# Masks of the last attention iteration by TensorE, gate weight copies one iteration earlier, phase and norm steps at other blocks

## The diff under test

- The gate weight copies (`gtb`) are issued in iteration 3 ahead of two `ffb` copies; two `ffb` copies move to iteration 4.
- In iteration 5 POOL's masks are left out. PE adds a mask tile MK (0 or -1e30) to the scores by products with the identity, and the score products go through the four heads within each half.
- The phase steps go from blocks 1 to 8 of iterations 0 and 1 to blocks 10 to 13, two q at a time; their sines go to blocks 1 and 3 of the next iteration.
- Norm steps 4 to 7 of the first half go two blocks later.
- Two waits of the kernel loads on POOL's queue are set to other counts.

```diff
--- before.py
+++ after.py
@@ -110,6 +110,8 @@
     RHO16 = fixed.take("RHO16", [128, 32], F32)[:, 0:16]
     TH16 = fixed.take("TH16", [128, 32], F32)[:, 0:16]
     A0 = fixed.word
+
+    MK = at("MK", 8256, [128, 2, 128], BF16)
     KP = ssmc[:, 0:17]
     CIDX = ssmc[:, 17:145]
 
@@ -243,7 +245,7 @@
     p_u, a_uev, p_ul, a_ul = sem("p_u"), sem("a_uev"), sem("p_ul"), sem("a_ul")
     g_zero, p_w1, a_w1, p_km, a_km, a_wd = (sem("g_zero"), sem("p_w1"), sem("a_w1"),
                                                     sem("p_km"), sem("a_km"), sem("a_wd"))
-    a_ec, g_hp0 = sem("a_ec"), sem("g_hp0")
+    a_ec, g_hp0, g_mk = sem("a_ec"), sem("g_hp0"), sem("g_mk")
     p_bu, p_y, a_gel, p_yt = sem("p_bu"), sem("p_y"), sem("a_gel"), sem("p_yt")
 
     p_glu, a_glu, v_ys = sem("p_glu"), sem("a_glu"), sem("v_ys")
@@ -376,12 +378,11 @@
             e.tensor_tensor(out=dst, in0=src, in1=dst, op=ALU.add).then_inc(v_acc, 1)
 
 
-    PHASE_STEPS = {(q // 2, 1 + 4 * (q % 2) + step): (q, step) for q in range(4) for step in range(4)}
-    PHASE_SINES = {(q // 2, 5 + 4 * (q % 2)): q for q in range(4)}
+    PHASE_STEPS = {(pair, 10 + step): [(2 * pair, step), (2 * pair + 1, step)] for pair in range(2) for step in range(4)}
+    PHASE_SINES = {(q // 2 + 1, 1 + 2 * (q % 2)): q for q in range(4)}
 
     def phases_step(e, it, bi):
-        if (it, bi) in PHASE_STEPS:
-            q, step = PHASE_STEPS[it, bi]
+        for q, step in PHASE_STEPS.get((it, bi), ()):
             if (q, step) == (1, 0):
                 for i in range(4):
                     e.wait_ge(d_uls[i], 32)
@@ -389,8 +390,8 @@
 
 
 
-    NORM_LN = {(2, 5): (0,), (2, 7): (1,), (2, 9): (2,), (2, 11): (3,), (2, 13): (4,), (2, 15): (5,), (3, 1): (6,),
-               (3, 3): (7,), (5, 5): (0,), (5, 7): (1,), (5, 9): (2,), (5, 11): (3,), (5, 13): (4,), (5, 15): (5,)}
+    NORM_LN = {(2, 5): (0,), (2, 7): (1,), (2, 9): (2,), (2, 11): (3,), (2, 15): (4,), (3, 1): (5,), (3, 3): (6,),
+               (3, 5): (7,), (5, 5): (0,), (5, 7): (1,), (5, 9): (2,), (5, 11): (3,), (5, 13): (4,), (5, 15): (5,)}
     NORM_MUL = NORM_LN
 
     def norm_mul(e, hq, m):
@@ -846,8 +847,21 @@
             e.wait_ge(g_q, done)
         if it or bi:
             e.wait_ge(a_exp, 16 * it + bi)
-        for hh in range(4):
-            for ki, kb in enumerate(key_blocks(it, bi)):
+        kbs = key_blocks(it, bi)
+        if it == 5:
+            if bi == 0:
+                e.wait_ge(g_mk, 3)
+            for ki, kb in enumerate(kbs):
+                osl = slice(ki * 128, (ki + 1) * 128)
+                for hh in range(4):
+                    e.matmul(PSALL[:, hh, osl], lhsT=ident[:], rhs=MK[:, ki + 2 - len(kbs), :], start=True, stop=False)
+                for half in range(2):
+                    for hh in range(4):
+                        ins = e.matmul(PSALL[:, hh, osl], lhsT=block_cols(Kg[1][32 * hh:32 * hh + 32, half, :], d, kb),
+                                       rhs=block_cols(Qg[1][32 * hh:32 * hh + 32, half, :], d, bi),
+                                       start=False, stop=(half == 1), tile_position=(32 * hh, 0))
+        for hh in range(4 if it < 5 else 0):
+            for ki, kb in enumerate(kbs):
                 for half in range(2):
                     ins = e.matmul(PSALL[:, hh, ki * 128:(ki + 1) * 128],
                                    lhsT=block_cols(Kg[it % 2][32 * hh:32 * hh + 32, half, :], d, kb),
@@ -859,7 +873,10 @@
         kbs = key_blocks(it, bi)
         if bi == 0:
             e.wait_ge(a_vev, 8 * (it + 1))
-        e.wait_ge(g_sel, n_masks[it, bi])
+        if it < 5:
+            e.wait_ge(g_sel, n_masks[it, bi])
+        else:
+            e.wait_ge(a_exp, 81 + bi)
         if it == 0 and bi == 0:
             e.wait_ge(g_vones, 2)
         if it == 0 and bi < 2:
@@ -1433,11 +1450,12 @@
                     e.dma_start(out=brb[:, lo:lo + 4, :], in_=src).then_inc(d_cb, 16)
             if it == 1:
                 e.dma_start(out=brb[:, 12:20, :], in_=w_out_d).then_inc(d_cb, 16)
-            for kk in {1: (0, 1, 2), 2: (3, 4, 5, 6), 3: (7, 8, 9, 10)}.get(it, ()):
+            if it == 3:
+                for n in range(0, 8, 2):
+                    e.dma_start(out=gtb[n:n + 2], in_=w_gate_d[n:n + 2]).then_inc(d_cg, 16)
+            for kk in {1: (0, 1, 2), 2: (3, 4, 5, 6), 3: (7, 8), 4: (9, 10)}.get(it, ()):
                 e.dma_start(out=ffb[kk], in_=w_ff_d[kk]).then_inc(d_cf, 16)
             if it == 4:
-                for n in range(0, 8, 2):
-                    e.dma_start(out=gtb[n:n + 2], in_=w_gate_d[n:n + 2]).then_inc(d_cg, 16)
                 e.dma_start(out=fdb, in_=w_fd_d[:, 14:22, :]).then_inc(d_cd, 16)
 
         for j in range(4):
@@ -1462,7 +1480,16 @@
             rope_add(e, 0, c)
         for it in range(6):
             for bi in range(16):
-                mask(e, it, bi)
+                if it < 5:
+                    mask(e, it, bi)
+                if (it, bi) == (4, 12):
+                    e.wait_ge(v_gen, V["turn", 3])
+                    e.memset(MK[:], 0.0).then_inc(g_mk, 1)
+                    e.wait_ge(g_mk, 1)
+                    for ki, sg in enumerate((-1, 1)):
+                        mv = MK[:, ki:ki + 1, :]
+                        e.affine_select(out=mv, in_=mv, pattern=[[0, 1], [sg, 128]], base=0, channel_multiplier=-sg,
+                                        compare_op=ALU.is_ge, fill=-1e30).then_inc(g_mk, 1)
                 if it == 5 and bi in (4, 8, 13):
                     load_kernels(e, (4, 8, 13).index(bi))
                 if it < 5:
@@ -1483,9 +1510,9 @@
 
     def load_kernels(e, q):
         if q == 0:
-            e.wait_ge(p_qk, 80)
+            e.wait_ge(p_qk, 85)
         elif q == 1:
-            e.wait_ge(p_pv, 80)
+            e.wait_ge(p_pv, 87)
         elif q == 2:
             e.wait_ge(v_gen, V["hp", 5])
         e.dma_start(out=SCB[q % 3][:], in_=mscr[q, :, 2:5, :]).then_inc(d_mb[q], 16)
```

## The program it belongs to

```python
proj = x @ w_in                        # q | k | v | ssm input | gate logits
scores = einsum("bnqrhd,bnkrhd->bnrhqk", q_blocks, k_blocks) / sqrt(64)
valid = (dist >= 0) & (dist <= back) & (key_sub >= 0)
scores = where(valid, scores, -1e30)
probs = softmax over keys; out = probs @ v
# S5: h_t = a_bar * h_(t-1) + b_bar u_t ; y = Re(C h) + D u
gates = sigmoid(gate_logits + b_gate)
mixed = gates[0] * y_attn + gates[1] * y_ssm
h = layer_norm(alpha * x + mixed @ w_out)
```

## The kernel as it stood

| what | value |
|---|---|
| median of 3 runs | 1251.24 us (1247.71 to 1251.73) |
| time of the profiled execution | 1254.63 us |
| its span, slowest core | 1253.1 us (cores: 1236.0 to 1253.1) |
| PE busy | 1157.6 us (92%) |
| DVE busy | 695.9 us (56%) |
| ACT busy | 396.9 us (32%) |
| POOL busy | 309.8 us (25%) |
| 260 to 280 us: PE, DVE busy; DMA share | 20.00, 18.82 us; 1.11 |
| 280 to 300 us: PE, DVE busy; DMA share | 17.38, 19.74 us; 0.96 |
| 440 to 455 us: PE, DVE busy; granted clock | 6.21, 3.18 us; 0.81 |
| 485 to 500 us: PE, DVE busy; granted clock | 11.25, 13.79 us; 0.93 |
| 500 to 520 us: PE, DVE busy; granted clock | 13.31, 18.58 us; 0.91 |

### Profiler output for the unedited kernel

The page is one execution under the profiler, slowest core; times in us unless marked ns, Lnnn a source line. Parts: engine busy times, 40 slices in busy tenths (PEclk is TensorE's granted clock), DMA queues, the critical chain, the costliest instruction groups (busy, mean ns, idle before and its releaser), DMA issues.

```text
span 1253.1 us, 20786 instructions; the slowest of 8 cores (1236.0 to 1253.1 us)
## 1 busy us (share of the span) xinstructions
PE 1157.6 (92%) x7496; PEld 595.2 (48%) x7496; DVE 695.9 (56%) x980; ACT 396.9 (32%) x532; POOL 309.8 (25%) x324
## 2 busy tenths in 40 slices
PE   4799889898999966779999999999999999999997
PEld 3564464555556533434444444444444444444443
DVE  5797957777776739955254646563621341153125
ACT  4562343334523234554225253341111111101110
POOL 4303634355454423303216163230000000000000
PEclk9899999999999978989999999999999999999999
DMA  9936989998696988668336338975274136226002
GB/s 158 195 101 154 120 149 124 133 147 105 93 99 93 112 179 268 212 247 280 108 101 218 113 133 238 256 245 176 84 255 165 50 131 223 101 67 235 35 18 84
DMA packets 53811, 188.21 MB, mean 150 GB/s; under 512 B 6256, under 2 KB 21360, under 8 KB 44400
## 3 DMA queue, kind: packets, MB, share of 16 engines
q1 hardware_dynamic: 40256, 120.78, 29.9%
q0 software_dynamic: 10288, 53.51, 29.0%
q10 hardware_dynamic: 3168, 12.58, 2.6%
HBM read 197.39 MB, written 58.18 MB: 204 GB/s over the span
## 4 chain that ended last, share of the span: by engine, by line
PE 75%; DMA 9%; DVE 7%; issue 4%; ACT 3%; POOL 1%; DVEq 0%; ACTq 0%; SPq 0%; POOLq 0%
PE ps L1145 24%; PE ps L1166 12%; PE ps L834 7%; PE ps L1070 7%; PE ps L885 6%; PE ps L1112 4%; DMA gtb<-w_gate 4%; PE ps L940 2%; PE ps L1085 2%; PE ps L1080 2%; PE ps L852 2%; DMA GH<-gtb 2%; DMA glog<-GS 2%; PE ps L871 2%; PE ps L1055 1%
## 5 line engine op out<-in xcount | busy, mean ns | idle before, releaser
L1145 PE MATMUL ps<-xT,WF 128*128 128x512 bf16 x1408 | 304.7, 379 | 0.0
L1145 PEld LDWEIGHTS ps<-xT,WF 128*128 128x128 bf16 x1408 | 137.7, 98 | 165.6
L834 PE MATMUL ps<-xT,WB 128*128 128x512 bf16 x768 | 180.0, 381 | 10.6 <-DVE RC L355 5.0
L753 DVE TENSOR_TENSOR AT<-ps,SG 128x512 bf16<-128x512 f32 x88 | 60.9, 692 | 208.9 <-PE ps L1145 204.2
L1166 PE MATMUL ps<-Wdn,AT 128*128 128x512 bf16 x704 | 152.6, 379 | 0.0
L1505 POOL TENSOR_SCALAR_AFFINE_SELECT PB<-PB 128x512 bf16<-128x512 bf16 x150 | 100.8, 691 | 135.3 <-ACT PB L1213 135.2
L1389 ACT ACTIVATE SG<-ps 128x512 f32<-128x512 f32 x88 | 52.6, 597 | 225.8 <-PE ps L1145 222.3
L1213 ACT ACTIVATE PB<-ps 128x1024 bf16<-128x1024 f32 (+1 forms) x96 | 80.1, 834 | 129.8 <-PE ps L852 128.3
L834 PEld LDWEIGHTS ps<-xT,WB 128*128 128x128 bf16 x768 | 70.7, 98 | 91.5 <-issue 19.7
L1166 PEld LDWEIGHTS ps<-Wdn,AT 128*128 128x128 bf16 x704 | 68.8, 98 | 83.1 <-issue 0.2
L885 PE MATMUL ps<-WB,xT 128*128 128x256 bf16 x768 | 99.2, 287 | 5.7 <-issue 3.4
(11 more groups left out here) (162 smaller groups left out, 1407.9 us busy)
## 6 DMA issues: line engine op xcount, KB each, us to landing
WF<-ffb SPq DMA_DIRECT2D x44, 1024.0 KB, 9.1
WG<-gtb SPq DMA_DIRECT2D x24, 512.0 KB, 4.3
ffb<-w_ff POOLq DMA_DIRECT2D x11, 1024.0 KB, 47.6
hscr<-HT ACTq DMA_DIRECT2D x16, 512.0 KB, 6.9
XJ<-hscr SPq DMA_DIRECT2D x16, 512.0 KB, 5.2
WB<-w_qkv POOLq DMA_DIRECT2D x5, 1536.0 KB, 14.4
out<-PRE SPq DMA_DIRECT2D x15, 512.0 KB, 2.7
XJ<-x POOLq DMA_DIRECT2D x12, 512.0 KB, 3.6
```

Of the source, the lines that this page charges most:

```text
L753: e.tensor_tensor(out=AT[:, f, :], in0=PS[1 + 2 * (f % 2)], in1=SG[:], op=ALU.mult).then_inc(v_at, 1)
L834: ins = e.matmul(PS[bank], lhsT=WB[it % 2][:, kt, off:off + 128], rhs=xT[:, kt, tc * 512:(tc + 1) * 512], start=(kt == 0), stop=(kt == NKT ...
L1145: ins = e.matmul(PS[2 * (f % 2) + which], lhsT=WF[kk % NWS][:, kt, which, (f % 2) * 128:(f % 2) * 128 + 128], rhs=xT[:, kt, qt * 512:(qt + ...
```

## Measured

The edit cost 2.2% of the run time.

| kernel | median us | ratio to the kernel before | 95% interval |
|---|---|---|---|
| before | 1250.76 | 1 | |
| changed | 1277.17 (1276.27 to 1279.11) | 1.0217 | 1.0196 to 1.0239 |

The changed kernel is slower by 26 us. The profiled execution has a span of 1276.2 us on its slowest core (cores: 1261.2 to 1276.2 us). Some executions of the experiments took 1330 us and more, with the cores of one die at a lower granted clock; they are left out of every ratio and median. Beside the experiments the kernel before had a median of 1251.9 us.

What follows compares the result with a forecast made beforehand. The prediction took TensorE to bound the kernel nearly everywhere. Its terms, -12 - 7 + 2 + 18 + 5 + 2 = +8 us, gave about 1260 us, range 1234 to 1278.

Steps and rivals of the forecast that it cites:

- The stop in iteration 2: First norm product waits for the last phase store, landing near 302 us; DVE and TensorE idle up to 23 us, 18 counted.
- The stop in iteration 1: At block 10, phases of q 2 and 3 wait for the stores of q 0 and 1: 5 us lost.
- Relief in iterations 0 and 1: Phases and sines out of the rotary blocks remove short waits; four groups and some rotary waits give 7 us.
- Last iteration: At its start, earlier gate copies remove TensorE's 10.57 us wait and the slow first unit: about 12 us gained.
- Masks by TensorE: Masks leave GpSimd; 124 more small products on TensorE meet a stage with DVE busy: 2 us lost, by estimate.
- The clock after a stop: After the stops at the phase stores, 2 us more lost for the clock.

## Review

### Why the prediction had the right sign and the wrong size

The prediction was 1260 us, +8 us; measured were 1277.17 us, +26 us, near the upper end of its range. It said that the change moves a wait out of the last iteration and makes two new ones at the phase stores, and all three are in the trace. The step that failed is the size of those two stops: it counted 18 and 5 us, and they took 30.9 and 19.2 us.

**The main cause of the loss is the two stops of TensorE for the phase stores, 30.9 us in iteration 2 and 19.2 us in iteration 1, together 50 us, of which gains elsewhere gave back about half.** With the phase steps and sines alone moved in the kernel before, the kernel took 1283.0 us (ratio 1.0259); with them alone put back in the changed kernel it took 1246.3 us (0.9971), and no wait of TensorE between 120 and 560 us was above 4 us. The second stop is as long as it is because weight copies run beside the store: with four of them put off the last two stores landed in 11.2 and 6.3 us and that stop was gone. (The whole kernel still took 1271.8 us, as the copies then slowed loads of the gate weights, for which TensorE waited 21.15 us.)

- *The stop in iteration 2, given as "up to 23 us", counted as 18: 30.9 us.* In the kernel before, the last two stores had taken 38.0 and 34.1 us. A landing near 302 us is about the mean of the two, 36 us, counted from the start of the exponential at 265.89 us. In the changed kernel that exponential started at 267.19 us, the store was issued 3.7 us after it, behind a table load and three sines, and took 40.6 us; the norm product would have run at 280.4 us. So the time from exponential to issue was put at nothing, the landing was 4.6 us longer than the mean, and the 5 us taken off "as stores have landed sooner in emptier stretches" were not there to take: the mean share of the DMA engines was 1.12 and 0.96 in the two 20 us from 260 us on. Two stores of iteration 0 had indeed landed in 20.5 and 12.2 us in the kernel before, but at shares of 0.98 and 0.94, which are hardly emptier.
- *The stop in iteration 1, counted as 5 us: 19.2 us.* The prediction let both pairs of phases wait; those of q 2 found their buffer free, and those of q 3 waited for the store of q 1. It was issued at 192.9 us and took 48.9 us, and the step that needs it came at 220.7 us. The 38.0 us of the longest store before would have given 10 us there, so twice what was counted, and the rest is the longer landing.
- *Relief in iterations 0 and 1, 7 us: about 18 us.* Iteration 0 went from 70.3 to 58.3 us, and iteration 1 up to the scores of block 11 from 44.9 to 38.5 us. The idle times of TensorE there, before the change, sum to about 14 us (8.2 in iteration 0 and 5.7 in iteration 1), and the prediction counted half of that. The other 4 us are the clock: the 627 products of iteration 0 took 62.05 us at a mean granted clock of 0.95 before, and 58.05 us at 1.00 after. This error went the other way and hid part of the first: the stops cost 27 us more than was counted and the relief gave 11 us more, which makes 16 of the 18 us between forecast and result. That a time within the range came out is in part luck, as the two errors offset each other.
- *Last iteration, -12 us: -11.3 us.* The wait of 10.57 us and the slow first unit went, as forecast. With the gate copies (and two other weight copies) alone moved in the kernel before it took 1244.6 us (0.9939), 8 us faster.
- *Masks by TensorE, 2 us lost: nothing to be seen.* The last iteration took 63.1 us with the gate copies moved and 61.6 us with the masks on TensorE and the norm steps moved as well, but the two kernels took 1244.6 and 1246.3 us. The masks never ran alone.
- *Left out: what the moved copies cost where they went.* Iteration 3 took 67.3 in place of 62.2 us in the changed kernel, and 65.1 us with the gate copies moved.
- *The clock after a stop, 2 us: about 5 us.* The mean granted clock from 285 to 316 us was 0.53, near the lower of its two levels (1.2 GHz). The first eight products after the second stop took 3.57 us in place of 1.89, and over its first groups of products TensorE lost 2.9 us after this stop and 2.5 us after the other, against the same groups at the full clock.

The Trainium skill, "DMA: Bandwidth & Descriptors", section "Queues, rings and completion order", states how transfers of different queues share an engine: "each SDMA engine round-robins between the queue rows it has work for, at *packet* granularity". By that the store on ACT's queue takes turns on the same engines with the copies of GpSimd's queue. The landing times agree with it: 40.6 us beside the copies, 6.3 us where four of them were put off. No run here shows the turns themselves, or tells them from a limit of the DRAM behind them.

### What to carry to other kernels

Before an issue of a transfer is moved nearer to its waiter, set the landing time of the same transfer in an equally loaded stretch against the room that is left, and take it whole: here 34 to 38 us against 10 to 12 us. Count the room from the issue and not from the work ahead of it (3.7 us here). Look for every reuse of the buffer, too, as a step that waits for it holds up all that stands behind it on its engine: here an accumulation that needed no store, and with it TensorE for 19.2 us. Copies that are only needed later are not free: moved away from one transfer (41 to 6 us) they took the next one (a load of 256 KB in 44.9 us).

### What the runs showed that was not expected

- A store of 768 KB from SBUF landed in 11.2 and 6.3 us in a stretch with few copies and in 25.6 to 48.9 us in the changed kernel, beside weight copies in DRAM. A mean DMA share near 1 does not tell which it will be: two such stores in iteration 0 of the kernel before landed in 20.5 and 12.2 us at shares of 0.98 and 0.94, and one in iteration 1 in 38.0 us at 1.03 and 1.13. Why is left open.
- The sixteen blocks of iteration 0 ran 12 us faster without the phase steps and sines, though the idle times of TensorE in it sum to only 8.2 us. The other 4 us came from its clock, which before fell after short idle times: the same products ran at a mean granted clock of 0.95 before and 1.00 after. Waits that a profile prints are thus not the whole of what the work in the way cost.
